# The up projection of a gated MLP: VectorE's order in the first unit, around the span switch and in the last unit, and TensorE's order in the last unit

## The chip, the core and the metric

The kernel runs on one core of a Trainium2 chip. The metric is the device time of one execution in microseconds (us), as a median of several runs. TensorE multiplies matrices into PSUM; VectorE and ScalarE do elementwise work and can read PSUM; GpSimd does elementwise work in SBUF; SyncE issues the DMAs. Each engine runs its own instructions in program order and waits for the others at semaphores.

## What is computed

One decoder layer: pooling mixer and attention, an output projection, and then the gated MLP with a causal depthwise convolution of width 3. The change lies in the first half of the MLP:

```python
h = rmsnorm(x, norm_ffn_pre[l])
up = causal_depthwise_conv(h @ w_up[l], conv_w[l], conv_b[l])
gate, val = up[..., :D_FF], up[..., D_FF:]
f = (jax.nn.silu(gate) * val) @ w_down[l]
```

The sequence has 2048 positions, the model 1024 channels, and D_FF is 2816.

## The kernel before

`phase_up` computes `h @ w_up`, the convolution and `silu(gate) * val`. The columns of D_FF come in 22 blocks of 128 (a block of the gate and the same block of the value together), the positions in two spans of 1024 (`parts`). A **unit** `u` is one block in one span, 44 in all: units 0 to 21 are the first span, 22 to 43 the second. Units 0, 1, 20, 21, 22, 23, 42 and 43 are written out, those between run in a hardware loop of two units a pass. Unit 21 is `ends` (`at_part_end`), unit 22 is `start` without being `first` (`past_part_end`): between them lies the span switch, where the seven right operands of the new span are loaded and split.

A unit is a 2 by 2 block product by Winograd's form of Strassen's method: seven products instead of eight, of sums of the operands' quarters. Left operands are `a11, s1, a12, s2, s4, s3, a22` (weights), right operands number 0 to 6 (rows of h). Every operand is split into a high and a low half of fp32r, and a product is 12 matmuls of 128x128 by 128x512 (four blocks of the contraction, three terms each). ScalarE makes the high halves (`left_half`, `right_half`), VectorE the low ones (`left_low`, one operation of 128x512; `right_low`, one of 128x2048, only at the start and at the span switch). GpSimd makes the sums s1 to s3 of the next unit (`left_sums`) and, every second unit, sums of the finished f (`f_sums`).

TensorE's order within a unit is `UP_ORDER`: s1t1, a12b21, s2t2, s4b22, s3t3, then a11b11 of the next unit (`opening`), then a22t4. Three of them go into the PSUM bank `value_chain` one after the other: s2t2; s3t3 on top of it; a22t4 on top of both. Between them VectorE reads the bank, and TensorE may add the next product only after that:

- `gate_part` (L2205) reads it after s2t2, and s3t3 waits for `gate_part_done`.
- the value's odd sum (L2286 and L2287, the columns of the odd tiles of the value) reads it after s3t3, and a22t4 waits for `value_odd_done` (L2354).
- `value_even` (L2189) reads it after a22t4.

The other steps of VectorE's order in `unit` (L2223): `keep_v` (L2200) after s1t1; `gate_odd` (L2278 to L2280) after s4b22; `shifted(0, ...)` (L2179), the two taps of the gate's convolution, after ScalarE's `tap` (L2139), which itself waits for `gate_odd_done`; `shifted(1, ...)`, the same for the value of the unit before; `f_of` (L2193), the product with the gate's silu; `carried_columns`, two columns from the span before. ScalarE's `keep_q` (L2147) of the next unit stands behind that `tap` in ScalarE's order, and TensorE's a12b21 waits for it. In the last unit VectorE and ScalarE also split the first operands of the down projection, as soon as their load has landed (L2124 to L2129, L2275 to L2285).

TensorE's side of a unit is the function `unit` at L2331, with `product` at L2313. All waits on `product_done` count products through `multiplied` (L1885). At the end of `phase_up` the engines wait for one another (L1930) before `phase_down` begins.

## Time and profile before

| | |
|---|---|
| Median of 3 runs | 2430.19 us (2427.38 to 2430.77) |
| The profiled execution's own time | 2429.78 us |
| Its span | 2428.0 us |
| TensorE matmul busy | 2326.3 us (96%) |
| VectorE busy | 1801.1 us (74%) |
| ScalarE busy | 1217.8 us (50%) |
| GpSimd busy | 1018.9 us (42%) |
| `phase_up` | from about 1125 us to 1994 us of the span |

Busy shares are means over all stages. Times in the rows are microseconds from the start of the span. A matmul's row shows 0.39 us from its start to its end, but matmuls overlap: at full clock one starts every 0.227 us.

### The profile page before, as it was taken

What the parts mean: (1) busy time and instruction counts of PE and PEld (TensorE: products, weight loads), DVE (VectorE), ACT (ScalarE), POOL (GpSimd) and SP (SyncE); (2) the same over time, 40 slices, a digit from 0 to 9 for tenths busy, and PEclk for the clock granted to TensorE, in tenths of its full rate; (3) what the DMA queues carried; (4) which work ended last, traced back from release to release, by engine and by line L of the source; (5) the groups of instructions that cost most, each with busy time, mean ns of one, the idle gap of its engine ahead of it and who ended that gap; (6) DMA issues with size and microseconds to landing.
All of it is one profiled execution on the core that took longest, in us unless ns stands there. A gap on an engine that the chain in (4) does not pass through costs nothing. (4 is left out here: it accounts for less than half of the span.)

```text
span 2428.0 us, 36799 instructions
## 1 busy us (share of the span) xinstructions
PE 2326.3 (96%) x11673; PEld 1948.3 (80%) x11673; DVE 1801.1 (74%) x2126; ACT 1217.8 (50%) x2114; POOL 1018.9 (42%) x758
## 2 busy tenths in 40 slices
PE   8999999989999989996999999989999999999997
PEld 6787887878888888884888888778888878888886
DVE  5434224999999977888999999999999973344575
ACT  4311114879889974555444444544444443342352
POOL 0000002776666653566454555455554521041642
PEclk9999999999999999998999999999999999999999
DMA  6412447153333325777233332633333324455584
GB/s 192 140 47 82 136 130 199 32 138 90 85 90 87 86 64 169 225 220 255 88 108 100 116 102 93 204 110 103 95 108 95 116 95 168 161 176 190 196 307 153
DMA packets 264699, 324.71 MB, mean 134 GB/s; under 512 B 12996, under 2 KB 185980, under 8 KB 259580
## 3 DMA queue, kind: packets, MB, share of 16 engines
q1 hardware_dynamic: 262268, 314.72, 41.8%
q0 software_dynamic: 2304, 8.39, 0.9%
q8 instruction: 69, 1.13, 0.2%
q14 instruction: 58, 0.48, 0.1%
HBM read 213.48 MB, written 109.58 MB: 133 GB/s over the span
## 5 line engine op out<-in xcount | busy, mean ns | idle before, releaser
L810 POOL TENSOR_TENSOR weight<-beta,stick 128x512 f32<-128x512 f32 (+3 forms) x320 | 304.8, 961 | 540.9 <-ACT beta L749 422.7
L2186 DVE SCALAR_TENSOR_TENSOR x<-up_cols,taps,x 128x1024 f32<-128x1024 f32 x174 | 263.9, 1517 | 14.4 <-ACT x L2083 11.4
L861 DVE TENSOR_TENSOR_SCAN stick<-z_ps,stick,beta 128x512 f32<-128x512 f32 x192 | 245.1, 1277 | 13.3 <-ACT z_ps L750 12.1
L535 PE MATMUL out_ps<-hT,w_hi 128*128 128x512 f32 x768 | 239.5, 393 | 2.4 <-DVEq L462 2.4
L2173 DVE TENSOR_TENSOR wu_lo<-wu_sums,wu_hi 128x512 fp32r<-128x512 f32 x175 | 213.3, 1219 | 0.0
L749 ACT ACTIVATE beta<-z_ps 128x512 f32<-128x512 f32 (+3 forms) x320 | 171.4, 536 | 57.5 <-PE z_ps L893 50.4
L2070 ACT ACTIVATE wu_hi<-wu_sums 128x512 fp32r<-128x512 f32 x175 | 109.5, 627 | 161.1 <-PE gate_odd_ps L2316 89.5
L2316 PE MATMUL value_chain_ps<-wide,wu_hi 128*128 128x512 f32 x528 | 177.0, 389 | 2.1 <-DVE up_cols L2208 2.1
L910 PE MATMUL wT_ps<-ident,weight 128*128 128x128 f32 x1088 | 173.3, 275 | 3.1 <-POOL weight L810 3.1
L535 PEld LDWEIGHTS out_ps<-hT,w_hi 128*128 128x128 f32 x768 | 145.0, 189 | 34.6 <-DVEq L462 2.8
L750 ACT ACTIVATE z_ps<-z_ps 128x512 f32<-128x512 f32 (+3 forms) x320 | 172.1, 538 | 0.0
L910 PEld LDWEIGHTS wT_ps<-ident,weight 128*128 128x128 f32 x1088 | 135.4, 141 | 32.0 <-POOL weight L810 4.8
L535 PE MATMUL out_ps<-hT,w_lo 128*128 128x512 f32 x384 | 150.2, 391 | 0.0
L2083 ACT ACTIVATE x<-up_cols,taps 128x1024 f32<-128x1024 f32 x87 | 108.4, 1246 | 78.7 <-DVE up_cols L2280 57.4
L1709 DVE TENSOR_TENSOR down_lo<-down_lo,down_hi 128x1024 fp32r<-128x1024 f32 (+1 forms) x57 | 71.7, 1264 | 95.1 <-ACT down_hi L1627 95.1
L1798 PE MATMUL down_ps<-down_hi 128*128 128x512 f32 x352 | 137.2, 390 | 1.6 <-DVE down_lo L1715 1.6
L2316 PE MATMUL value_chain_ps<-wide,wu_lo 128*128 128x512 f32 x352 | 137.0, 389 | 0.0
L1798 PE MATMUL down_ps<-down_hi,down_lo 128*128 128x512 f32 x352 | 136.9, 389 | 0.0
L1798 PE MATMUL down_ps<-down_lo,down_hi 128*128 128x512 f32 x352 | 136.9, 389 | 0.0
L921 PE MATMUL o_ps<-wT_f,v_f 128*128 128x128 f32 x1024 | 136.1, 276 | 0.0
L921 PEld LDWEIGHTS o_ps<-wT_f,v_f 128*128 128x128 f32 x1024 | 125.3, 193 | 0.0
L2316 PE MATMUL value_chain_ps<-x_t,wu_hi 128*128 128x512 f32 x352 | 111.0, 397 | 13.0 <-DVE up_cols L2287 13.0
(279 smaller groups left out, 6205.4 us busy)
## 6 DMA issues: line engine op xcount, KB each, us to landing
wu_f<-in_w_up SPq DMA_DIRECT2D x44, 512.0 KB, 4.9
bridge<-in_w_up SPq DMA_DIRECT2D x44, 512.0 KB, 5.0
f_scratch<-f_sum SPq DMA_DIRECT2D x88, 256.0 KB, 2.0
down_lo<-f_scratch SPq DMA_DIRECT2D x44, 512.0 KB, 3.4
f_scratch<-x SPq DMA_DIRECT2D x66, 256.0 KB, 2.1
down_b<-in_w_down SPq DMA_DIRECT2D x65, 256.0 KB, 3.9
x_scratch<-x SPq DMA_DIRECT2D x56, 256.0 KB, 2.8
first_head<-qk_scratch SPq DMA_DIRECT2D x24, 512.0 KB, 10.0
```

Of the source, the lines that this page charges most:

```text
L535: m = pe.matmul(out_ps[half + j][:, :], w[slot][:, k, :], hT[h][:, k, j * BANK:(j + 1) * BANK], start=(k == 0 and t == 0), stop=(k == kc - ...
L749: act.activation(beta[u % stick_in][:, 0:w], z_ps[u % bank_ring][:, 0:w], ACT.Sigmoid, scale=scale).then_inc(beta_done, 1)
L750: act.activation(z_ps[u % bank_ring][:, 0:w], z_ps[u % bank_ring][:, 0:w], ACT.Sigmoid, scale=-scale).then_inc(rest_done, 1)
L810: pool.tensor_tensor(weight[v % weight_ring][:, 0:w], beta[v % stick_in][:, 0:w], stick[q % 2][:, at:at + w], ALU.mult).then_inc(weight_do ...
L861: dve.tensor_tensor_scan(stick[q % 2][:, at:at + w][:, ::-1], backwards, beta[u % stick_in][:, 0:w], start, ALU.mult, ALU.bypass).then_inc ...
L910: m = pe.transpose(wT_ps[u % bank_ring][:, b * P:(b + 1) * P], weight[u % weight_ring][:, b * P:(b + 1) * P], c["ident"][:, :])
L921: m = pe.matmul(o_ps[q % 2][:, 0, :], v_f[:, key // P + b, :, :], wT_f[whole_before[u] % wT_ring][:, b, :], start=False, stop=False, skip_ ...
L1798: m = pe.matmul(ps[t][:, :], x[left][:, at:at + P], w, start=(not adds and k == 0 and j == 0), stop=(k == n_k - 1 and j == 2), skip_group_ ...
L2070: act.activation(a_hi[UP_LEFT.index(operand)], left_source(operand, e), ACT.Copy).then_inc(wu_hi_done, 1)
L2173: dve.tensor_tensor(a_lo[i], left_source(operand, e), as_f32(a_hi[i]), ALU.subtract).then_inc(wu_done, 1)
L2186: dve.scalar_tensor_tensor(out=conv[h], in0=cols[:, h, 2 - back:2 - back + span], scalar=column(kind, h, e), in1=conv[h], op0=ALU.mult, op ...
L2316: m = pe.matmul(bank[:, :], w[left][:, k, :], x[right][:, k, :], start=(not adds and k == 0 and t == 0), stop=(k == half - 1 and t == 2), ...
```

## The change

VectorE's value odd sum becomes a helper `value_odd`, and `gate_odd` another. In the units that run through the loop, and in all but four of the written out ones, the order stays. It moves in unit 0, in unit 21, in unit 22 and in unit 43. In unit 43 TensorE's order changes as well: s4b22 runs as two halves of six matmuls, with s3t3 between them, and `UP_LAST_ORDER` says so to the counting of `product_done`.

```diff
+UP_LAST_ORDER = ("s1t1", "a12b21", "s2t2", "s3t3", "s4b22", "a22t4")
...
-            at_the_end = isinstance(u, int) and u == units - 1 and product == "a22t4"
-            return 7 * u + (1 if at_the_end else 2) + UP_ORDER.index(product)
+            order = UP_LAST_ORDER if isinstance(u, int) and u == units - 1 else UP_ORDER
+            return 7 * u + 2 + order.index(product)
...
+                def value_odd(u, e):
+                    dve.wait_ge(product_done, multiplied(u, "s3t3"))
+                    dve.tensor_tensor(tiles_of(1, 1), tiled(value_chain[e]), tiled(v), ALU.add).then_inc(value_odd_done, 1)
+
+                def gate_odd(u, e):
+                    dve.wait_ge(product_done, multiplied(u, "s4b22"))
+                    dve.wait_ge(gate_part_done, u + 1)
+                    dve.tensor_tensor(tiles_of(0, 1), tiled(gate_odd_ps[e]), tiles_of(0, 1), ALU.add).then_inc(gate_odd_done, 1)
...
                         left_low(u + 1, 1 - e, "a11")
                         right_low(part, 6)
+                        shifted(1, 1 - e, value_tap_done, u - 1, value_conv)
+                        carried_columns(u, part, j)
+                        value_odd(u, e)
                         left_low(u + 1, 1 - e, "s1")
-                        convolved(u, part, j, e, pair)
+                        f_of(u - 1, 1 - e, pair - (1 - e))
                         copy_taps(j + 1, 1 - e)
...
                         if first:
                             right_low(part, 5)
+                            gate_part(u, e)
+                            value_odd(u, e)
                         if not last:
                             left_low(u + 1, 1 - e, "s1")
-                        gate_part(u, e)
+                        if not first:
+                            gate_part(u, e)
...
                     if ends:
+                        value_odd(u, e)
                         right_low(part + 1, 1)
...
+                    if last:
+                        value_odd(u, e)
+                    gate_odd(u, e)
...
-                    dve.wait_ge(product_done, multiplied(u, "s3t3"))
-                    dve.tensor_tensor(tiles_of(1, 1), tiled(value_chain[e]), tiled(v), ALU.add).then_inc(value_odd_done, 1)
+                    if not (start or ends or last):
+                        value_odd(u, e)
...
-                def product(bank, left, right, adds=False):
-                    for k in range(half):
+                def product(bank, left, right, adds=False, first=0, end=half):
+                    for k in range(first, end):
...
-                    m.then_inc(product_done, 1)
+                    if end == half:
+                        m.then_inc(product_done, 1)
...
-                    product(gate_odd_ps[e], 4, 4)
+                    product(gate_odd_ps[e], 4, 4, end=half // 2 if last else half)
                     ready(u, "s3", part)
                     pe.wait_ge(gate_part_done, u + 1)
                     product(value_chain[e], 5, 5, adds=True)
-                    if not last:
+                    if last:
+                        product(gate_odd_ps[e], 4, 4, first=half // 2)
+                    else:
                         opening(u + 1, 1 - e, part + 1 if at_part_end(u, part) else part)
```

VectorE in **unit 0**, from the low half of right operand 5 (`x_t_lo`) to the gate's taps (`x<-up_cols,taps,x`). `up_cols<-value_chain_ps,up_v` is `gate_part` where it comes first and the value's odd sum where it comes second, `x_t<-x_t` is the low half of right operand 6. Before:

```order
L2177 TENSOR_TENSOR x_t_lo<-x_t_lo,wide 128x2048
L2173 TENSOR_TENSOR wu_lo<-wu_sums,wu_hi 128x512
L2208 TENSOR_TENSOR up_cols<-value_chain_ps,up_v 128x4x128
L2177 TENSOR_TENSOR x_t<-x_t 128x2048
L2173 TENSOR_TENSOR wu_lo<-bridge,wu_hi 128x512
L2173 TENSOR_TENSOR wu_lo<-wu_sums,wu_hi 128x512
L2280 TENSOR_TENSOR up_cols<-gate_odd_ps,up_cols 128x4x128
L2173 TENSOR_TENSOR wu_lo<-wu_sums,wu_hi 128x512
L2287 TENSOR_TENSOR up_cols<-value_chain_ps,up_v 128x4x128
L2186 SCALAR_TENSOR_TENSOR x<-up_cols,taps,x 128x1024 x2
```

The same stretch of VectorE's order in the changed kernel:

```order
L2179 TENSOR_TENSOR x_t_lo<-x_t_lo,wide 128x2048
L2210 TENSOR_TENSOR up_cols<-value_chain_ps,up_v 128x4x128
L2214 TENSOR_TENSOR up_cols<-value_chain_ps,up_v 128x4x128
L2175 TENSOR_TENSOR wu_lo<-wu_sums,wu_hi 128x512
L2179 TENSOR_TENSOR x_t<-x_t 128x2048
L2175 TENSOR_TENSOR wu_lo<-bridge,wu_hi 128x512
L2175 TENSOR_TENSOR wu_lo<-wu_sums,wu_hi 128x512
L2219 TENSOR_TENSOR up_cols<-gate_odd_ps,up_cols 128x4x128
L2175 TENSOR_TENSOR wu_lo<-wu_sums,wu_hi 128x512
L2188 SCALAR_TENSOR_TENSOR x<-up_cols,taps,x 128x1024 x2
```

The odd sum has moved from the end of the stretch to the third row, directly behind `gate_part`, and s1's low half and right operand 6 now stand behind both.

VectorE in **unit 22**, the first of the second span, from the low half of right operand 6 to the gate's taps; the first `x<-up_cols,taps,x` is the value's taps of unit 21, `x<-x` its f. Before:

```order
L2177 TENSOR_TENSOR x_t<-x_t 128x2048
L2173 TENSOR_TENSOR wu_lo<-wu_sums,wu_hi 128x512
L2186 SCALAR_TENSOR_TENSOR x<-up_cols,taps,x 128x1024 x2
L2215 COPY up_cols<-up_carry 128x2x2
L2198 TENSOR_TENSOR x<-x 128x1024
L2168 TENSOR_SCALAR taps<-cols 128x8
L2173 TENSOR_TENSOR wu_lo<-bridge,wu_hi 128x512
L2173 TENSOR_TENSOR wu_lo<-wu_sums,wu_hi 128x512
L2280 TENSOR_TENSOR up_cols<-gate_odd_ps,up_cols 128x4x128
L2173 TENSOR_TENSOR wu_lo<-wu_sums,wu_hi 128x512
L2287 TENSOR_TENSOR up_cols<-value_chain_ps,up_v 128x4x128
L2186 SCALAR_TENSOR_TENSOR x<-up_cols,taps,x 128x1024 x2
```

The same stretch in the changed kernel:

```order
L2179 TENSOR_TENSOR x_t<-x_t 128x2048
L2188 SCALAR_TENSOR_TENSOR x<-up_cols,taps,x 128x1024 x2
L2226 COPY up_cols<-up_carry 128x2x2
L2214 TENSOR_TENSOR up_cols<-value_chain_ps,up_v 128x4x128
L2175 TENSOR_TENSOR wu_lo<-wu_sums,wu_hi 128x512
L2200 TENSOR_TENSOR x<-x 128x1024
L2170 TENSOR_SCALAR taps<-cols 128x8
L2175 TENSOR_TENSOR wu_lo<-bridge,wu_hi 128x512
L2175 TENSOR_TENSOR wu_lo<-wu_sums,wu_hi 128x512
L2219 TENSOR_TENSOR up_cols<-gate_odd_ps,up_cols 128x4x128
L2175 TENSOR_TENSOR wu_lo<-wu_sums,wu_hi 128x512
L2188 SCALAR_TENSOR_TENSOR x<-up_cols,taps,x 128x1024 x2
```

The same twelve rows in another order: the odd sum stands in fourth place instead of eleventh, s1's low half has moved behind it, and only one operation is left between `gate_odd` and the gate's taps.

VectorE in **unit 43**, the last one, from `gate_part` to `value_even`; `wu_lo<-wu_lo,wu_hi` and `wu_lo<-wu_f,wu_hi` are the down projection's first low halves. Before:

```order
L2208 TENSOR_TENSOR up_cols<-value_chain_ps,up_v 128x4x128
L2277 TENSOR_TENSOR wu_lo<-wu_lo,wu_hi 128x1024
L2280 TENSOR_TENSOR up_cols<-gate_odd_ps,up_cols 128x4x128
L2285 TENSOR_TENSOR wu_lo<-wu_f,wu_hi 128x512
L2287 TENSOR_TENSOR up_cols<-value_chain_ps,up_v 128x4x128
L2186 SCALAR_TENSOR_TENSOR x<-up_cols,taps,x 128x1024 x2
L2191 TENSOR_TENSOR up_cols<-value_chain_ps,up_q 128x4x128
```

In the changed kernel:

```order
L2210 TENSOR_TENSOR up_cols<-value_chain_ps,up_v 128x4x128
L2289 TENSOR_TENSOR wu_lo<-wu_lo,wu_hi 128x1024
L2214 TENSOR_TENSOR up_cols<-value_chain_ps,up_v 128x4x128
L2219 TENSOR_TENSOR up_cols<-gate_odd_ps,up_cols 128x4x128
L2297 TENSOR_TENSOR wu_lo<-wu_f,wu_hi 128x512
L2188 SCALAR_TENSOR_TENSOR x<-up_cols,taps,x 128x1024 x2
L2193 TENSOR_TENSOR up_cols<-value_chain_ps,up_q 128x4x128
```

The odd sum has moved ahead of `gate_odd` and of the second low half, but not ahead of the first.

## Rows read from the trace of the kernel before

**Rows 1.** The page's busy time of the whole span, TensorE

```profile
PE 2326.3 (96%) x11673; PEld 1948.3 (80%) x11673; DVE 1801.1 (74%) x2126; ACT 1217.8 (50%) x2114; POOL 1018.9 (42%) x758
```

**Rows 2.** Engines by stretch: stretch, its length, busy times (instructions), granted clock, DMA

```profile
1540.00:1610.00 70.00, 58.60 (x247) 46.99 (x246) 66.87 (x66) 36.37 (x42) 30.44 (x16) 0.95 0.51 170
1586.70:1590.60 3.90, 3.90 (x9) 3.04 (x10) 3.87 (x3) 0.69 (x2) 3.82 (x3) 0.50 0.36 134
1610.00:1900.00 290.00, 290.00 (x1281) 240.23 (x1280) 275.65 (x289) 134.16 (x185) 150.06 (x93) 1.00 0.33 104
...
1989.90:1992.90 3.00, 3.00 (x8) 1.86 (x6) 1.44 (x2) 1.06 (x1) 0.00 (x0) 0.52 0.00 0
```

**Rows 3.** TensorE's waits, 1110 to 2010 us: total, times, longest

```profile
PE value_chain_ps L2316 <- DVE up_cols L2287: 13.0, 4, 6.4
```

**Rows 4.** Timeline of TensorE, units 0 and 1: start, length, idle before and releaser

```profile
1148.55 0.47 PE L2316 MATMUL value_chain_ps<-wide,wu_hi 128*128 128x512 f32 x1 [0.27 <-DVE up_cols L2208]
...
1155.26 0.70 PE L2316 MATMUL value_chain_ps<-x_t,wu_hi 128*128 128x512 f32 x2 [1.00 <-DVE up_cols L2287]
...
1168.96 0.39 PE L2316 MATMUL value_chain_ps<-wide,wu_hi 128*128 128x512 f32 x1
```

**Rows 5.** Timeline of VectorE, units 0 and 1

```profile
1147.73 0.68 DVE L2208 TENSOR_TENSOR up_cols<-value_chain_ps,up_v 128x512 f32<-128x512 f32 x1
1148.33 3.06 DVE L2177 TENSOR_TENSOR x_t<-x_t 128x2048 fp32r<-128x2048 f32 x1
...
1166.59 0.68 DVE L2208 TENSOR_TENSOR up_cols<-value_chain_ps,up_v 128x512 f32<-128x512 f32 x1
```

**Rows 6.** Timeline of TensorE at the span switch, units 21 to 23

```profile
1558.29 0.70 PE L2316 MATMUL value_chain_ps<-x_t,wu_hi 128*128 128x512 f32 x2 [2.93 <-DVE up_cols L2287]
...
1563.85 0.61 PE L2316 MATMUL gate_even_ps<-wide,wu_hi 128*128 128x512 f32 x2
...
1586.64 1.19 PE L2316 MATMUL value_chain_ps<-x_t,wu_hi 128*128 128x512 f32 x2 [6.37 <-DVE up_cols L2287]
...
1591.33 0.40 PE L2316 MATMUL value_odd_ps<-wide,wu_hi 128*128 128x512 f32 x1
...
1602.25 0.39 PE L2316 MATMUL value_chain_ps<-wide,wu_hi 128*128 128x512 f32 x1
```

**Rows 7.** Timeline of VectorE at the span switch

```profile
1558.40 2.91 DVE L2186 SCALAR_TENSOR_TENSOR x<-up_cols,taps,x 128x1024 f32<-128x1024 f32 x2 [0.26 <-ACT x L2083]
1561.23 2.29 DVE L2177 TENSOR_TENSOR wide<-wide 128x2048 fp32r<-128x2048 f32 x1
...
1577.74 2.60 DVE L2186 SCALAR_TENSOR_TENSOR x<-up_cols,taps,x 128x1024 f32<-128x1024 f32 x2
...
1586.42 3.91 DVE L2186 SCALAR_TENSOR_TENSOR x<-up_cols,taps,x 128x1024 f32<-128x1024 f32 x2
...
1593.94 4.26 DVE L2186 SCALAR_TENSOR_TENSOR x<-up_cols,taps,x 128x1024 f32<-128x1024 f32 x2 [0.21 <-ACT x L2083]
...
1601.34 0.68 DVE L2208 TENSOR_TENSOR up_cols<-value_chain_ps,up_v 128x512 f32<-128x512 f32 x1
```

**Rows 8.** Timeline of ScalarE at the span switch: the gate's tap and `keep_q`

```profile
1584.90 1.24 ACT L2083 ACTIVATE x<-up_cols,taps 128x1024 f32<-128x1024 f32 x1 [10.31 <-DVE up_cols L2280]
...
1586.57 0.58 ACT L2080 ACTIVATE up_q<-gate_even_ps 128x512 f32<-128x512 f32 x1
```

**Rows 9.** Timeline of VectorE, unit 43

```profile
1985.48 1.23 DVE L2277 TENSOR_TENSOR wu_lo<-wu_lo,wu_hi 128x1024 fp32r<-128x1024 f32 x1 [4.25 <-ACT wu_hi L2126]
...
1993.01 0.69 DVE L2191 TENSOR_TENSOR up_cols<-value_chain_ps,up_q 128x512 f32<-128x512 f32 x1 [1.64 <-PE value_chain_ps L2316]
```

**Rows 10.** Timeline of ScalarE, unit 43: silu, and the down stage's first instruction

```profile
1991.40 1.06 ACT L2149 ACTIVATE x<-x 128x1024 f32<-128x1024 f32 x1 [2.77 <-DVE x L2186]
1994.01 1.25 ACT L1679 ACTIVATE x<-up_cols,taps 128x1024 f32<-128x1024 f32 x1 [1.55 <-PEq L1930]
```

**Rows 11.** Timeline of TensorE, unit 43: a22t4

```profile
1988.65 0.70 PE L2316 MATMUL value_chain_ps<-x_t,wu_hi 128*128 128x512 f32 x2 [2.71 <-DVE up_cols L2287]
```

More of the change, by code:

```diff
@@ L2215, in carried_columns @@
                         dve.tensor_copy(cols[:, :, 0:2].unsqueeze(3), carry[:, :, :, bass.ds(j, 1)]).then_inc(carried, 1)
-                def convolved(u, part, j, e, pair):
-                    shifted(1, 1 - e, value_tap_done, u - 1, value_conv)
-                    carried_columns(u, part, j)
-                    f_of(u - 1, 1 - e, pair - (1 - e))
                 def unit(u, part, j, e, pair):
@@ L2277, in unit @@
                         dve.tensor_tensor(down["lo"][:, 0:a["d"]], as_f32(down["lo"][:, 0:a["d"]]), as_f32(down["hi"][:, 0:a["d"]]), ALU.subtract)
-                    dve.wait_ge(product_done, multiplied(u, "s4b22"))
-                    dve.wait_ge(gate_part_done, u + 1)
-                    dve.tensor_tensor(tiles_of(0, 1), tiled(gate_odd_ps[e]), tiles_of(0, 1), ALU.add).then_inc(gate_odd_done, 1)
+                    if last:
+                        value_odd(u, e)
+                    gate_odd(u, e)
                     if not last:
```

## The prediction

> **What bounds the kernel now.** Read in this order: busy times of the page, engines by stretch, TensorE's waits, then the timelines of the engines at the places that the change touches. Over the whole span TensorE is the busy engine, 96% [rows 1]. Inside `phase_up` it waits for the value's odd sum four times, 13.0 us in all [rows 3]: 1.00 us in unit 0 [rows 4], 2.93 in unit 21 and 6.37 in unit 22 [rows 6], 2.71 in unit 43 [rows 11]. These four places are what the change moves. In the loops TensorE has no gap: busy 290.00 of 290.00 us from 1610 to 1900, with 12 matmuls, a product, in 290.00 / 1281 x 12 = 2.72 us [rows 2]. So whatever TensorE loses or gains before a loop stays in the time.
>
> The question is what ends last at each place. From 1540 to 1610 us, the span switch, VectorE is busy 66.87 of 70 us and TensorE 58.60 [rows 2]: there VectorE is the bound, and a wait of TensorE is only TensorE being early for a queue that has no hole. The reader is to see that in VectorE's timeline: between the gate's taps of unit 21 at 1558.40 and `gate_part` of unit 23 at 1601.34 the one wait of any size is 0.21 us, for ScalarE [rows 7]. And TensorE's s3t3 of unit 23 starts at 1602.25 [rows 6], 0.23 us after that `gate_part` ends (1601.34 + 0.68 = 1602.02), where the release itself takes 0.14 us, as in unit 0 from 1147.73 + 0.68 to 1148.55 [rows 4, 5]. All lead is used up there, and from then on TensorE runs without a gap.
>
> **The change, part by part.** No instruction is added or removed; halving s4b22 in unit 43 keeps its 12 matmuls. Only order and waits change.
>
> *Unit 0.* `gate_part` takes the place of s1's low half, 0.60 us earlier (rows 1147.73 and 1148.33 lie 0.60 apart), so at 1147.13, and VectorE is free at 1147.73 [rows 5]. s3t3 loses its wait of 0.27 us and a slow first matmul: it starts about 0.4 us sooner than 1148.55 [rows 4] and ends 2.72 + 0.2 us later, near 1151.1. VectorE now stands still for it from 1147.73 to about 1151.15, **3.4 us**, where it had work before. Queued behind are s1's low half and right operand 6. The odd sum runs 1151.15 to 1151.75, s1 to 1152.35, operand 6 takes 3.06 us [rows 5], so to 1155.4, and a22t4, which needs operand 6 too, starts at 1155.55 instead of 1155.26 [rows 4]: one wait has taken the place of the other, 0.3 us longer. The rest of VectorE's queue is late by the 3.4 us, and by about 0.1 us more because the gate's taps follow `gate_odd` more closely. `gate_part` of unit 1 moves from 1166.59 to 1170.1 and ends at 1170.8; s3t3 of unit 1, at 1168.96 before without a wait [rows 4], starts at about 1170.95. That is **+2.0 us**. After it VectorE has caught up, and nothing gives TensorE the time back before unit 21. Ends: 0, if unit 1 hid all of it, and +3.5, if all of VectorE's stop came through. I take the sum of the rows.
>
> *Unit 21.* The odd sum moves into a hole of VectorE's queue (it waits there for right operand 1), so a22t4 loses its 2.93 us [rows 6] and runs that much earlier. Next is a12b21 of unit 22, at 1563.85 [rows 6], which needs right operand 2; that is ready at 1561.23 + 2.29 = 1563.52 [rows 7], and operand 2 stands behind the gate's taps, which wait for ScalarE at 1558.40 before and after. TensorE waits there instead, and VectorE goes on as before: **0**. The cover is VectorE's queue up to 1602; without it the 2.93 us would be gained.
>
> *Unit 22.* The value's taps move up by the 0.60 us of s1's low half, to 1577.14, and end at 1579.75 [rows 7]; the odd sum follows the small copy, 1579.9 to 1580.6, and a22t4 starts at 1580.75 instead of 1586.64, 5.9 us sooner. But the twelve operations of the stretch are the same ones, so VectorE's queue gains nothing. It loses a little: `gate_odd` now stands behind the odd sum, some 0.5 us later, and ScalarE's tap with it, from 1584.90 to 1585.4, ending at 1586.65 [rows 8]; the gate's taps, at 1586.42 before, start at about 1586.8 [rows 7]. So `gate_part` of unit 23 ends at 1602.4 and s3t3 starts at 1602.55 instead of 1602.25: **+0.3 us**. TensorE's lead goes elsewhere on the way: s1t1 ends at 1586.2, a12b21 of unit 23 waits for `keep_q` (1586.57 + 0.5 + 0.58 = 1587.65) [rows 8], and with three products from 1587.8 TensorE is at s3t3 at 1596.0 and waits 6.4 us. Ends: -4.6 us (below) and +1.0, if the tap runs later still.
>
> *TensorE's clock there.* After the wait of 6.37 us at 1586.64 the next product took until 1591.33, 4.69 us instead of 2.72, with a granted clock of 0.50, which is 1.2 of 2.4 GHz, from 1586.70 to 1590.60 [rows 2, 6]. Before, that fell where VectorE was the bound, and cost nothing. Now the long wait ends at s3t3 of unit 23, from where on TensorE has no slack: 4.69 - 2.72 = **+2.0 us** stay. Ends: 0, if the clock holds, and 2.0.
>
> *Unit 43.* VectorE's split for the down projection, which waits for a load, starts at 1985.48 as before; the odd sum takes the next place, 1.15 us after it (1.23 less the 0.08 by which operations overlap, as in [rows 5]), and ends at 1987.3, so a22t4 starts at about 1987.45 instead of 1988.65 [rows 9, 11]. s4b22's second half runs under that wait, and only 1.2 of the 2.71 us go. What is late next is the gate: `gate_odd` comes 0.60 us later, and with it tap, taps and silu, which then ends at 1991.40 + 0.60 + 1.06 = 1993.06 [rows 10]. `value_even`, last before (1993.01 + 0.69 = 1993.70) [rows 9], is done earlier, at 1992.7. The down stage began 0.31 us after the last engine, at 1994.01 [rows 10], and now begins at 1993.4: **-0.6 us**. Ends: -1.2, if silu doesn't count, and +0.6, if the gate's delay alone comes through.
>
> The sum is 2.0 + 0 + 0.3 + 2.0 - 0.6 = +3.7 us on the profiled execution's 2429.78 us, so 2433.5. The median of the runs is 0.4 us above that execution: **2433.9 us**, 0.15% more. A measurement can tell about 0.2%, 4.9 us, from no change, so this counts as no change.
>
> **A rule against this reading.** The Trainium skill, Perfetto Trace Analysis, section Identifying the Most-Contended Engine, says to take the engine with the highest occupancy and to free that one first; over the whole span that is TensorE, and by it the sum would be -13 us or more (the first rival). Its next section, Optimization Strategy, grants that the most contended engine can change over time; the stretch from 1540 to 1610 us bears that out, 66.87 against 58.60 [rows 2].
>
> **The rivals.**
> *Faster: the waits simply go.* TensorE is the bound everywhere, VectorE absorbs its stops, and the four waits leave: 13.0 us [rows 3] and the slow product, 2.0 us, so 2430.2 - 15 = 2415 us. For it: the four waits are real and their releaser is the instruction that moves. Against it: VectorE's queue without a hole to 1601.34 [rows 7]. Chance 0.14.
> *VectorE gets the shared port back.* Two pairs of taps take 3.91 and 4.26 us against 2.60 where nothing disturbs them [rows 7], while GpSimd is busy 3.82 of 3.90 us [rows 2]; with the low halves between them VectorE loses some 4.6 us up to 1601.34. If GpSimd's work came to lie elsewhere, s3t3 of unit 23 would come 4.3 us sooner, its wait would be short and the clock hold: 2.0 - 4.3 - 0.6 = -2.9, 2427.3 us. The Trainium skill, SBUF — State Buffer, section SBUF: two separate sides, says that GpSimd and a VectorE operation with two SBUF inputs exclude each other for a whole instruction, so it counts what meets what. Against it: GpSimd starts its sums when unit 21's f is done, which moves by the same half microsecond as VectorE's queue. Chance 0.05.
> *The clock holds at unit 23*: 2431.9 us. Chance 0.13.
> *Slower: the clock falls in unit 1 too.* a22t4 of unit 0 and s3t3 of unit 1 each wait nearly 2 us. After the wait of 2.71 us in unit 43 the granted clock was 0.52 from 1989.90 on [rows 2, 11], after the 2.93 us of unit 21 the next two products took 1563.85 - 1558.29 = 5.56 us, full rate [rows 6]. If it falls, 2.0 us more: 2435.9 us, over the bound together with the other terms. It decides from a granted clock of about half in unit 0's a22t4 or unit 1's s3t3; the upper end of unit 0's stop would do the same. Chance 0.28.
> *The change doesn't do what it says* only in unit 43, where the odd sum can't pass the split that waits for a load; that is in the sum.
>
> **How the numbers follow.** The forecast has 0.40. With the held clock and the shared port, no change has 0.40 + 0.13 + 0.05 = 0.58, slower 0.28, faster 0.14. The forecast's own range is 2431 to 2436 us. The range for 8 in 10 goes from the port's case less half the scatter of the runs shown (2427.3 - 1.7, so 2425) to the slower case with unit 0's upper end (2435.9 + 1.5, so 2438); outside stays the fast rival.
>
> **What would show it.** Right: in unit 0 VectorE idles some 3.4 us before the odd sum, and TensorE waits at a22t4 for a low half of 128x2048 and nearly 2 us at s3t3 of unit 1. Around 1587 TensorE's waits of 2.93 and 6.37 us are gone, new ones stand at a12b21 of units 22 and 23 and 6 us at s3t3 of unit 23, for `gate_part`, with a half clock behind. In unit 43 the wait is about 1.5 us, and the down stage follows silu. Wrong: s3t3 of unit 23 within few microseconds of TensorE's own arrival, or VectorE's queue with a hole between the two marks at the switch.

## The result, and the profile after

| | before | after |
|---|---|---|
| Median of 7 runs each | 2427.82 us (2426.25 to 2432.52) | 2436.89 us (2433.29 to 2438.72) |
| The profiled execution's own time | 2429.78 us | 2438.72 us |
| Its span | 2428.0 us | 2437.0 us |
| `phase_up`, first matmul to the down stage's first | 868.79 us | 875.39 us |

The change is slower: the ratio of the two kernels' times, taken over all these runs, is 1.0030, with a 95% interval of 1.0019 to 1.0042, which is +7.3 us (4.6 to 10.2); the two medians alone lie 9.1 us apart. Of the 9.0 us between the two spans 6.60 lie in `phase_up`, 2.14 ahead of it and 0.26 behind it, where the two programs are the same. Those parts scatter: over the eleven profiles of this study `phase_up` began between 1120.50 and 1129.34 us. So profiles are compared here within `phase_up`, from its first matmul, and the times of the runs decide the rest.

TensorE's and VectorE's busy times on the page of the changed kernel:

```profile
PE 2333.8 (96%) x11673; PEld 1954.4 (80%) x11673; DVE 1801.7 (74%) x2126; ACT 1217.2 (50%) x2114; POOL 1020.7 (42%) x758
```

The same instructions as in [rows 1], but TensorE is busy 7.5 us longer: the same matmuls took longer, and the rows below show where its clock was low. TensorE's waits of the changed kernel from 1110 to 2010 us (total, times, longest), those that the change moved:

```profile
PE value_chain_ps L2328 <- DVE up_cols L2210: 10.6, 3, 6.5
...
PE down_ps L1798 <- PEq L1932: 2.9, 1, 2.9
PE gate_even_ps L2328 <- DVE wide L2179: 2.4, 1, 2.4
PE value_chain_ps L2328 <- DVE up_cols L2214: 2.0, 2, 1.5
PE gate_even_ps L2328 <- ACT up_q L2082: 1.3, 1, 1.3
```

The odd sum (now L2214) kept TensorE 13.0 us before [rows 3] and keeps it 2.0 us now. But `gate_part` (L2210) keeps it 10.6 us instead of 2.1, right operand 2 2.4 us, `keep_q` 1.3 us and the end of the stage 2.9 us. The waits moved to the next thing in VectorE's queue. One by one, in TensorE's timeline of the changed kernel (start, length, idle before and releaser):

```profile
1157.32 0.70 PE L2328 MATMUL value_chain_ps<-x_t,wu_hi 128*128 128x512 f32 x2 [0.91 <-issue]
...
1174.36 0.77 PE L2328 MATMUL value_chain_ps<-wide,wu_hi 128*128 128x512 f32 x1 [3.16 <-DVE up_cols L2210]
...
1570.12 1.19 PE L2328 MATMUL gate_even_ps<-wide,wu_hi 128*128 128x512 f32 x2 [2.41 <-DVE wide L2179]
...
1587.25 0.70 PE L2328 MATMUL value_chain_ps<-x_t,wu_hi 128*128 128x512 f32 x2 [0.48 <-DVE up_cols L2214]
...
1594.29 0.71 PE L2328 MATMUL gate_even_ps<-wide,wu_hi 128*128 128x512 f32 x2 [1.32 <-ACT up_q L2082]
...
1609.18 0.76 PE L2328 MATMUL value_chain_ps<-wide,wu_hi 128*128 128x512 f32 x1 [6.47 <-DVE up_cols L2210]
...
1996.85 0.70 PE L2328 MATMUL value_chain_ps<-x_t,wu_hi 128*128 128x512 f32 x2 [1.48 <-DVE up_cols L2214]
...
2002.77 0.47 PE L1798 MATMUL down_ps<-wu_hi 128*128 128x512 f32 x1 [2.94 <-PEq L1932]
```

In order: unit 0's a22t4 (right operand 6 came last), s3t3 of unit 1, a12b21 of unit 22, a22t4 of unit 22, a12b21 of unit 23, s3t3 of unit 23, a22t4 of unit 43, the down stage. Against [rows 4, 6, 11] the long waits have moved from a22t4 to the two s3t3 that stand ahead of a loop. What the wait does to TensorE's clock is in the engines by stretch (length, busy times, granted clock, DMA):

```profile
1174.40:1177.00 2.60, 2.60 (x6) 2.09 (x7) 2.60 (x4) 0.10 (x1) 1.27 (x2) 0.50 0.00 0
1570.10:1574.00 3.90, 3.88 (x11) 3.08 (x12) 3.90 (x3) 3.90 (x4) 3.27 (x1) 0.59 0.23 86
1609.20:1613.00 3.80, 3.80 (x9) 3.02 (x10) 3.73 (x4) 1.24 (x1) 1.86 (x2) 0.50 0.00 0
1996.80:2000.20 3.40, 2.97 (x12) 2.17 (x12) 2.50 (x4) 1.24 (x1) 0.00 (x0) 1.00 0.00 0
```

Behind the waits of 3.16 us (unit 1) and 6.47 us (unit 23) the granted clock is 0.50, which is 1.2 of 2.4 GHz, and behind the 2.41 us at a12b21 of unit 22 it is 0.59. Behind the 1.48 us in unit 43 it is 1.00, where it was 0.52 in [rows 2]. From s3t3 of unit 1 to that of unit 2 the kernel before takes 19.04 us and the changed one 20.55; from unit 23 to unit 24 they take 19.05 and 21.55.

The balance of `phase_up`, by marks that both traces have (s3t3's first matmul in each unit, counted from the stage's first):

| stretch | before | after | difference |
|---|---|---|---|
| start to s3t3 of unit 1 | 43.72 | 46.98 | +3.26 |
| to s3t3 of unit 2 | 19.04 | 20.55 | +1.51 |
| to s3t3 of unit 23 (loop, span switch) | 414.25 | 414.27 | +0.02 |
| to s3t3 of unit 24 | 19.05 | 21.55 | +2.50 |
| to s3t3 of unit 42 (loop) | 342.72 | 342.72 | 0.00 |
| to the down stage | 30.01 | 29.32 | -0.69 |
| sum | 868.79 | 875.39 | +6.60 |

At the span switch, where 9.3 us of TensorE's waits for the odd sum went down to 0.5, the time between the marks is the same to 0.02 us, which is less than the scatter of that stretch (0.3 us, below).

### The profile page after: what moved, and what is told of

It reads as the page before. It is cut to its first block and busy times, and to the rows that moved or that the text cites. A ratio compares the mean times of both kernels' runs of the same rounds, so it can differ in the third digit from the quotient of the medians.

```text
span 2437.0 us, 36799 instructions
## 1 busy us (share of the span) xinstructions
PE 2333.8 (96%) x11673; PEld 1954.4 (80%) x11673; DVE 1801.7 (74%) x2126; ACT 1217.2 (50%) x2114; POOL 1020.7 (42%) x758
## 5 line engine op out<-in xcount | busy, mean ns | idle before, releaser
L2328 PE MATMUL value_chain_ps<-wide,wu_hi 128*128 128x512 f32 x528 | 178.8, 393 | 10.6 <-DVE up_cols L2210 10.6
L2328 PEld LDWEIGHTS value_chain_ps<-wide,wu_hi 128*128 128x128 f32 x528 | 100.0, 189 | 32.6 <-DVE wu_lo L2175 10.4
```

The costliest lines, as they stand in the source:

```text
L2328: m = pe.matmul(bank[:, :], w[left][:, k, :], x[right][:, k, :], start=(not adds and k == 0 and t == 0), stop=(k == half - 1 and t == 2), ...
```

## Experiments

The table collects what each kernel's profile shows between the same marks, and its time against its own runs of the kernel before. From unit 24 to unit 42 all take 342.7 us, and the kernels before and after the same 361.76 us from unit 2 to 21, so the column from 2 to 23 is about the switch. Three kernels have the order of before there: before, e1_unit0 and e3_last, with 414.25, 414.59 and 414.34, so that 0.3 us is the scatter of this column. The diffs are against the kernel before, or against the kernel that the text names; lines that only take a moved operation from its old place are left out of some of them.

| kernel | start to unit 1 | unit 1 to 2 | 2 to 23 | 23 to 24 | 42 to down | `phase_up` | ratio of times (95%) |
|---|---|---|---|---|---|---|---|
| before | 43.72 | 19.04 | 414.25 | 19.05 | 30.01 | 868.79 | |
| after | 46.98 | 20.55 | 414.27 | 21.55 | 29.32 | 875.39 | 1.0030 (1.0019 to 1.0042) |
| e1_unit0 | 46.49 | 21.98 | 414.59 | 19.04 | 28.67 | 873.49 | 1.0021 (1.0009 to 1.0034) |
| e2_unit22 | 43.73 | 19.04 | 414.30 | 20.86 | 30.08 | 870.73 | 1.0012 (1.0001 to 1.0022) |
| e3_last | 43.77 | 19.04 | 414.34 | 19.04 | 29.41 | 868.31 | 1.0001 (0.9991 to 1.0011) |
| e4_fill | 46.99 | 19.17 | 414.49 | 19.18 | 29.29 | 871.84 | 1.0018 (1.0008 to 1.0028) |
| e5_light | 43.81 | 19.04 | 413.09 | 20.99 | 29.95 | 869.60 | 1.0009 (1.0000 to 1.0018) |
| e6_unit21 | 43.68 | 19.04 | 414.80 | 19.04 | 28.74 | 868.02 | 1.0005 (0.9996 to 1.0014) |
| e7_hole | 43.84 | 19.04 | 412.82 | 19.14 | 30.30 | 867.86 | 1.0004 (0.9995 to 1.0013) |
| e8_best | 43.86 | 19.04 | 413.95 | 19.04 | 27.83 | 866.44 | 0.9994 (0.9985 to 1.0002) |
| e9_best_fill | 43.67 | 19.04 | 413.28 | 19.16 | 27.83 | 865.69 | 0.9993 (0.9984 to 1.0002) |

### The parts alone

**e1_unit0** is the kernel before with the change's order in unit 0 and nowhere else.

```diff
                         if first:
                             right_low(part, 5)
+                            gate_part(u, e)
+                            value_odd(u, e)
                         if not last:
                             left_low(u + 1, 1 - e, "s1")
-                        gate_part(u, e)
+                        if not first:
+                            gate_part(u, e)
...
-                    dve.wait_ge(product_done, multiplied(u, "s3t3"))
-                    dve.tensor_tensor(tiles_of(1, 1), tiled(value_chain[e]), tiled(v), ALU.add).then_inc(value_odd_done, 1)
+                    if not (first):
+                        value_odd(u, e)
```

> Only unit 0's order is changed (gate_part and the odd sum ahead of s1's low half). Theory: VectorE's stop of 3.7 us before the odd sum is what costs; s3t3 of unit 1 starts about 3.2 us later after the start of phase_up than before and then runs partly at half clock, so the time rises by 4.5 to 5 us, and the span switch and unit 43 keep their waits of 2.9, 6.4 and 2.7 us. Rival (the cost sits at the span switch, unit 0 costs only its 0.3 us at a22t4): the time rises by less than 1 us.

TensorE's s3t3 of unit 1 and a22t4 of unit 22 in its timeline:

```profile
1166.99 0.77 PE L2324 MATMUL value_chain_ps<-wide,wu_hi 128*128 128x512 f32 x1 [3.17 <-DVE up_cols L2210]
...
1587.18 1.19 PE L2324 MATMUL value_chain_ps<-x_t,wu_hi 128*128 128x512 f32 x2 [6.34 <-DVE up_cols L2214]
```

The new wait of 3.17 us ahead of s3t3 of unit 1 is there, and the 6.34 us at the switch have stayed. s3t3 of unit 1 starts 2.77 us later than before, and the way to unit 2 takes 21.98 us, 2.94 more, at half clock. `phase_up` is 4.70 us longer, and the time by 5.1 us (2.2 to 8.3). The order in unit 0 is the larger part of the loss, and a part of it is the clock.

**e2_unit22** is the kernel before with the order of unit 22 alone.

```diff
                         right_low(part, 6)
+                        shifted(1, 1 - e, value_tap_done, u - 1, value_conv)
+                        carried_columns(u, part, j)
+                        value_odd(u, e)
                         left_low(u + 1, 1 - e, "s1")
-                        convolved(u, part, j, e, pair)
+                        f_of(u - 1, 1 - e, pair - (1 - e))
```

> Only unit 22's order is changed (the odd sum behind the value's taps). Theory: VectorE is the bound there, so a22t4 of unit 22 runs about 6 us sooner and s3t3 of unit 23 starts where it did, within 0.5 us, after a wait of about 6 us, and runs at a granted clock of about half: the time rises by 2 to 3 us. Rival (TensorE is the bound): the 6.4 us go and the time falls by 5 us or more.

TensorE's a22t4 of unit 22, a12b21 and s3t3 of unit 23 in its timeline:

```profile
1580.51 0.70 PE L2322 MATMUL value_chain_ps<-x_t,wu_hi 128*128 128x512 f32 x2 [0.48 <-DVE up_cols L2214]
...
1587.54 0.70 PE L2322 MATMUL gate_even_ps<-wide,wu_hi 128*128 128x512 f32 x2 [1.30 <-ACT up_q L2082]
...
1602.45 0.76 PE L2322 MATMUL value_chain_ps<-wide,wu_hi 128*128 128x512 f32 x1 [6.47 <-DVE up_cols L2210]
```

The wait of 6.37 us [rows 6] is 0.48, and a22t4 runs 6 us sooner; all of it stands again ahead of s3t3 of unit 23, 6.47 us, which comes 414.30 us after s3t3 of unit 2 where it was 414.25. Behind it the clock is at half, and unit 24 comes 1.81 us late. The reading by which removed waits are removed time expected this run to be faster; it is slower.

**e3_last** is the kernel before with unit 43's orders alone, VectorE's and TensorE's.

```diff
+                    if last:
+                        value_odd(u, e)
+                    gate_odd(u, e)
...
-                    product(gate_odd_ps[e], 4, 4)
+                    product(gate_odd_ps[e], 4, 4, end=half // 2 if last else half)
...
-                    if not last:
+                    if last:
+                        product(gate_odd_ps[e], 4, 4, first=half // 2)
+                    else:
```

> Only unit 43 is changed (VectorE's odd sum ahead of gate_odd, TensorE's fourth product in two halves). Theory: TensorE's wait falls from 2.7 to about 1.5 us, but the down stage now waits for silu; it starts 0.6 to 0.7 us sooner, and the time falls by that, which can't be told from no change. Rival (a22t4 sets the start of the down stage): it starts 1.2 us sooner or more, with the slow product gone up to 2.8 us.

From unit 42 to the down stage it takes 29.41 us, 0.60 less than before. In the time that is not distinguishable from none. The three parts add up: 4.70 + 1.94 - 0.48 = 6.16 us of `phase_up` against 6.60 for the change, and their ratios of the times to 1.0034 against 1.0030. What is left for unit 21's part is near nothing. That they add up so closely is in part chance, since e1_unit0's 4.70 holds 2.94 us of the clock in unit 1, where the change has 1.51, and 1.34 us less than before from unit 42 to the down stage, where its order is that of before.

### The clock

**e4_fill** is the changed kernel with matmuls that nobody reads in TensorE's two new waits, into a bank that is free and started anew by the next product.

```diff
+FILLED = {1: 12, 23: 26}
...
                     ready(u, "s3", part)
+                    if isinstance(u, int) and u in FILLED:
+                        pe.wait_ge(v_done, u)
+                        for _ in range(FILLED[u]):
+                            pe.matmul(value_last[1 - e][:, :], a_hi[5][:, 0, :], x_hi[5][:, 0, :], start=True, stop=True)
                     pe.wait_ge(gate_part_done, u + 1)
```

> The change, with 12 matmuls ahead of s3t3 in unit 1 and 26 in unit 23, into a bank that is free there; nothing reads their result. They fill TensorE's waits for gate_part. Theory (the clock falls behind the long waits and that is paid, since TensorE has no slack from there on): s3t3 of unit 1 and of unit 23 take 2.7 us each at full clock, and the time is 3 to 4 us below the change's, 3 to 4 us above that of before. Rival (the low clock behind these waits costs nothing): the time stays that of the change, or rises if the matmuls delay s3t3.

s3t3 of units 1 and 23 in its TensorE timeline:

```profile
1171.72 0.50 PE L2330 MATMUL value_chain_ps<-wide,wu_hi 128*128 128x512 f32 x1 [0.34 <-DVE up_cols L2212]
...
1605.38 0.50 PE L2330 MATMUL value_chain_ps<-wide,wu_hi 128*128 128x512 f32 x1 [0.52 <-DVE up_cols L2212]
```

And the stretches behind them, by engine:

```profile
1171.70:1177.00 5.30, 5.28 (x23) 4.40 (x24) 5.30 (x6) 1.77 (x2) 3.26 (x3) 1.00 0.00 0
1605.40:1611.00 5.60, 5.60 (x25) 4.63 (x26) 5.60 (x6) 1.77 (x2) 3.27 (x3) 1.00 0.00 0
```

The granted clock is 1.00 at both places, and the next units come after 19.17 and 19.18 us. s3t3 of unit 1 starts where it starts in the changed kernel (46.99 and 46.98 us), and the marks 2 to 23 hold: the fillers change little but the clock. `phase_up` is 3.55 us shorter than the changed kernel's. The ratio of the times, 1.0018 against 1.0030, says some 3 us as well, but with intervals that overlap; it is 4.4 us (1.9 to 6.8) above before, where 3 to 4 were expected. So of its 6.60 us about 4 are the clock, 1.51 + 2.50 by the marks, and the rest is VectorE's stop in unit 0, +3.26, less what unit 43 gives.

### What bounds the span switch

**e5_light** has the order of unit 22 and a VectorE that does less there: right operand 6 of the second span is split in one of its four blocks.

```diff
-                def right_low(part, operand):
+                def right_low(part, operand, blocks=half):
...
-                        right_low(part, 6)
+                        right_low(part, 6, 1)
```

> Unit 22's order alone, and VectorE's queue ahead of it 1.6 us shorter: of right operand 6 of the second span only one of four blocks gets its low half (128x512 instead of 128x2048), the other three keep the full value as their low half, so that part of the products is computed from other numbers. Nothing of TensorE is taken away. Theory (VectorE's queue sets s3t3 of unit 23): s3t3 of unit 23 starts 1.5 to 1.7 us sooner than with unit 22's order alone, counted from s3t3 of unit 2, its wait falls from 6.5 to about 4.9 us, and the time is some 1.5 us lower. Rival (TensorE's own order or ScalarE sets it): s3t3 of unit 23 starts where it did.

s3t3 of unit 23 in its TensorE timeline:

```profile
1600.47 0.77 PE L2323 MATMUL value_chain_ps<-wide,wu_hi 128*128 128x512 f32 x1 [6.49 <-DVE up_cols L2211]
```

Counted from s3t3 of unit 2, as expected, s3t3 of unit 23 comes 1.21 us sooner than in e2_unit22 (413.09 against 414.30), less than the 1.5 to 1.7. The rest was lost ahead of the place: VectorE's low half of right operand 1, which waits for a load, starts 0.17 us later here and takes 2.98 us instead of 2.77. Counted from s3t3 of unit 22, behind that load, it comes after 26.52 us, where e2_unit22 has 28.12: 1.60 us less, all of what VectorE was relieved of (0.69 us for the split instead of 2.28). VectorE is the bound. The expectation of a shorter wait was a slip: the odd sum comes 1.6 us sooner too, TensorE moves up with it, and the wait stays at 6.49 us.

**e6_unit21** is the kernel before with the order of unit 21 alone.

```diff
                     if ends:
+                        value_odd(u, e)
                         right_low(part + 1, 1)
```

> Only unit 21's order is changed (the odd sum ahead of right operand 1). Theory: TensorE's wait of 2.6 to 2.9 us at a22t4 goes and comes back as one of 2.3 to 2.7 us at a12b21 of unit 22, for the low half of right operand 2; s3t3 of unit 23 starts within 0.4 us of before, and the time is the same. Rival (the wait simply goes): the time falls by 2.5 us or more.

a12b21 and a22t4 of unit 22 in its TensorE timeline:

```profile
1562.50 0.70 PE L2322 MATMUL gate_even_ps<-wide,wu_hi 128*128 128x512 f32 x2 [2.38 <-DVE wide L2179]
...
1585.52 1.19 PE L2322 MATMUL value_chain_ps<-x_t,wu_hi 128*128 128x512 f32 x2 [4.73 <-DVE up_cols L2214]
```

The 2.93 us at a22t4 of unit 21 [rows 6] came back as 2.38 us at a12b21 of unit 22, for right operand 2. There is no gain: 414.80 us from unit 2 to 23, 0.55 more than before where up to 0.4 was expected. One thing is to be seen at its end, in its timelines of VectorE (`gate_part` of unit 23) and TensorE (s3t3):

```profile
1600.20 0.68 DVE L2210 TENSOR_TENSOR up_cols<-value_chain_ps,up_v 128x512 f32<-128x512 f32 x1
...
1602.12 0.39 PE L2322 MATMUL value_chain_ps<-wide,wu_hi 128*128 128x512 f32 x1
```

`gate_part` is over at 1600.20 + 0.68 = 1600.88, but s3t3 starts only at 1602.12, without a wait: TensorE's slow products in unit 22 (s3t3 4.29 us, a22t4 5.26) have become the bound. Before, the two engines reached that point together: a22t4 ended at 1591.33, and four products of 2.72 us later it was 1602.2, with s3t3 at 1602.25 [rows 6]. The half clock there was free before by a tenth of a microsecond, not by several: in e1_unit0 and e3_last, with the order of before, a22t4 of unit 22 took 5.25 and 5.11 us instead of 4.69, and TensorE came last.

**e7_hole** puts the gate's odd sum and the value's into unit 21's hole, ahead of the split that waits for right operand 1.

```diff
                     if ends:
+                        gate_odd(u, e)
+                        value_odd(u, e)
                         right_low(part + 1, 1)
```

> Only unit 21's order is changed, and gate_odd moves too: gate_odd, then the odd sum, both ahead of right operand 1, where VectorE waits for a load. Theory: VectorE's queue loses up to 1.2 us there, and the gate's tap of ScalarE comes sooner, so that the wait before the gate's taps goes as well; s3t3 of unit 23 starts 0.6 to 1.5 us sooner than before. Rival (the queue isn't the bound, or the load moves with it): less than 0.3 us.

VectorE's queue is filled where it stood still, and s3t3 of unit 23 comes 1.43 us sooner (412.82 us after unit 2's). It is the one order at the switch that moves the mark. The time is not distinguishable from before's.

### A version that beats the changed kernel

**e8_best** is e7_hole, with unit 43 in another way: TensorE's order as before, the odd sum at once behind s3t3, and the down projection's splits behind the gate's taps on VectorE and behind the gate's tap on ScalarE.

```diff
                     tap(0, e, gate_tap_done)
+                    if last:
+                        act.wait_ge(start_in, 16)
...
                     shifted(0, e, gate_tap_done, u, gate_conv)
+                    if last:
+                        dve.wait_ge(start_hi_done, 1)
+                        dve.tensor_tensor(down["lo"][:, 0:a["d"]], as_f32(down["lo"][:, 0:a["d"]]), as_f32(down["hi"][:, 0:a["d"]]), ALU.subtract)
+                        dve.wait_ge(start_hi_done, 2)
+                        dve.tensor_tensor(down["lo"][:, a["d"]:], down["b_f"], as_f32(down["hi"][:, a["d"]:]), ALU.subtract)
```

> Units 0 and 22 as before, unit 21 with gate_odd and the odd sum ahead of right operand 1, and in unit 43, with TensorE's order of before: VectorE's odd sum directly behind s3t3, the down projection's two low halves behind the gate's taps, and ScalarE's tap ahead of its high halves. Theory: s3t3 of unit 23 0.6 to 1.5 us sooner; in unit 43 TensorE's wait at a22t4 falls to about 0.8 us, and the down stage starts 1.8 to 2.3 us sooner than before counted from s3t3 of unit 43; the time falls by 2.5 to 3.5 us, about 0.1%. Rival (the end of unit 43 waits for something else): the down stage starts less than 1 us sooner.

a22t4 of units 22 and 43 and the down stage's first product in its TensorE timeline:

```profile
1583.22 1.19 PE L2323 MATMUL value_chain_ps<-x_t,wu_hi 128*128 128x512 f32 x2 [4.73 <-DVE up_cols L2214]
...
1984.25 0.70 PE L2323 MATMUL value_chain_ps<-x_t,wu_hi 128*128 128x512 f32 x2 [0.88 <-DVE up_cols L2214]
...
1989.28 0.47 PE L1798 MATMUL down_ps<-wu_hi 128*128 128x512 f32 x1 [2.07 <-PEq L1932]
```

From unit 42 to the down stage it takes 27.83 us, 2.18 less than before: the wait that VectorE's split for the down projection had caused [rows 9, 11] is 0.88 us, without s4b22 being cut. Some 1.3 us of this is the clock behind a22t4, since e1_unit0 and e6_unit21, with the order of before in unit 43 and a clock that held, take 28.67 and 28.74. At the switch only 0.30 us of e7_hole's 1.43 are left, where 0.6 to 1.5 were expected, since s3t3 and a22t4 of unit 22 took 4.42 and 5.25 us and TensorE came last, as in e6_unit21.

**e9_best_fill** adds 18 matmuls that nobody reads ahead of a22t4 of unit 22.

```diff
+FILLED = 22
...
                     ready(u, "a22", part)
+                    if isinstance(u, int) and u == FILLED:
+                        pe.wait_ge(v_done, u)
+                        for _ in range(18):
+                            pe.matmul(value_last[1 - e][:, :], a_hi[6][:, 0, :], x_hi[6][:, 0, :], start=True, stop=True)
                     pe.wait_ge(value_odd_done, u + 1)
```

> The version of e8_best with 18 matmuls ahead of a22t4 in unit 22, into a bank that is free there, whose result nothing reads. Theory: they keep the clock up through TensorE's wait, a22t4 of unit 22 takes 2.7 us instead of up to 5.2, TensorE is back at s3t3 of unit 23 before VectorE, and from s3t3 of unit 2 to s3t3 of unit 23 it takes 412.6 to 413.2 us (before: 414.25); phase_up is 3 to 4 us shorter than before, and the time lies 3 to 4 us below, 0.12 to 0.16%. Rival (VectorE's queue sets s3t3 of unit 23 whatever TensorE's clock): the stretch takes what it took in e8_best, 413.95 us.

The fillers, a22t4 of unit 22 and s3t3 of unit 23 in its TensorE timeline:

```profile
1583.25 4.24 PE L2367 MATMUL value_odd_ps<-x_t,wu_hi 128*128 128x512 f32 x18
...
1589.70 1.22 PE L2325 MATMUL value_chain_ps<-x_t,wu_hi 128*128 128x512 f32 x2 [2.21 <-DVE up_cols L2216]
...
1605.33 0.47 PE L2325 MATMUL value_chain_ps<-wide,wu_hi 128*128 128x512 f32 x1 [0.18 <-DVE up_cols L2212]
```

VectorE is the bound again at s3t3 of unit 23 (0.18 us of wait), and `phase_up` is 865.69 us, 3.10 less than before and 9.70 less than the changed kernel. The fillers did not hold the clock: they end 2.2 us ahead of a22t4, which starts at a granted clock of 0.50 and takes 4.38 us. The mark comes 413.28 us after unit 2's, just outside what was expected. Both of the last two kernels are clearly faster than the changed one; against the kernel before, 0.9994 and 0.9993 with intervals up to 1.0002, no gain is shown, where 2.5 to 4 us were expected.

## Why the prediction was right, and where its size was wrong

The forecast was 2433.9 us, +3.7, with a chance of 0.58 for no change; the time is 2436.9 us, inside the range of 2425 to 2438, and slower by 0.3%, which had 0.28. The case that came is the slower rival, "the clock falls in unit 1 too", on top of a term that was too small. That forecast and time lie only 3.0 us apart is partly luck: the forecast stands on a median before of 2430.19 us, which seven runs put at 2427.82, and the change by the ratio is +7.3 us, twice the +3.7.

- **Unit 0: the step that failed, by its size.** Forecast +2.0 for s3t3 of unit 1, measured +3.26, near the upper end of +3.5. VectorE's timeline of the changed kernel, from `gate_part` of unit 0 to that of unit 1:

```profile
1149.38 0.68 DVE L2210 TENSOR_TENSOR up_cols<-value_chain_ps,up_v 128x512 f32<-128x512 f32 x1
1153.72 0.69 DVE L2214 TENSOR_TENSOR up_cols<-value_chain_ps,up_v 128x512 f32<-128x512 f32 x1 [3.67 <-PE value_chain_ps L2328]
...
1154.93 2.28 DVE L2179 TENSOR_TENSOR x_t<-x_t 128x2048 fp32r<-128x2048 f32 x1
1157.13 1.78 DVE L2175 TENSOR_TENSOR wu_lo<-bridge,wu_hi 128x512 fp32r<-128x512 f32 x1
...
1161.58 3.63 DVE L2188 SCALAR_TENSOR_TENSOR x<-up_cols,taps,x 128x1024 f32<-128x1024 f32 x2
...
1173.53 0.68 DVE L2210 TENSOR_TENSOR up_cols<-value_chain_ps,up_v 128x512 f32<-128x512 f32 x1
```

  and GpSimd's sum s1 beside it:

```profile
1155.16 3.20 POOL L2041 TENSOR_TENSOR wu_sums<-wu_f 128x512 f32<-128x512 f32 x1 [11.34 <-DVE wu_lo L2175]
```

  In the trace before, GpSimd's sum s1, and VectorE's low half behind right operand 6 and the gate's taps:

```profile
1147.95 1.29 POOL L2039 TENSOR_TENSOR wu_sums<-wu_f 128x512 f32<-128x512 f32 x1 [6.38 <-DVE wu_lo L2173]
...
1151.31 0.68 DVE L2173 TENSOR_TENSOR wu_lo<-bridge,wu_hi 128x512 fp32r<-128x512 f32 x1
...
1155.03 3.23 DVE L2186 SCALAR_TENSOR_TENSOR x<-up_cols,taps,x 128x1024 f32<-128x1024 f32 x2
```

  VectorE stands still for 3.67 us (forecast 3.4), as told. But `gate_part` of unit 1 comes 46.15 us after the stage's start where the working had 1170.1 - 1125.24 = 44.86: 1.29 us more. Of this 0.43 is the odd sum's later start, since s3t3 of unit 0 did not start 0.4 us sooner but 0.09 later: TensorE was still in s4b22, which runs there at a granted clock of 0.50 and took 4.66 us here, 4.33 in e1_unit0 and 5.02 in e2_unit22. So this part is scatter: in e1_unit0, with the same order, s3t3 did start 0.37 us sooner, and s3t3 of unit 1 came 2.77 us late and not 3.26. The rest is company: the low half behind right operand 6 takes 1.78 us instead of 0.68, +1.10, and the gate's taps 3.63 instead of 3.23, +0.40, against -0.78 for right operand 6 itself, 2.28 instead of 3.06 [rows 5]; 0.14 lies in gaps. Moving s1's low half moved GpSimd's s1 sum, which waits for it, and it now meets other operations of VectorE. The sum takes 3.20 us, where 1.29 is what it took before. e1_unit0 repeats these durations (1.77, 3.63 and 3.20 us); no run moves GpSimd's sum alone, so that it is the cause is read from the rows. The Trainium skill, SBUF — State Buffer, section SBUF: two separate sides, says that a GpSimd operation that reads SBUF and a VectorE operation with two SBUF inputs exclude each other for a whole instruction; the trace agrees: right operand 6 ends at 1157.21, the sum 1.15 us later at 1158.36, and the low half 0.55 us after the sum, where they take 1.29 and 0.68 us undisturbed. The working took the order of one queue and left its neighbours where they were.

- **The clock in unit 1: a rival, and it came.** Forecast as a case of +2.0 us with a chance of 0.28; +1.51 in the changed kernel, +2.94 in e1_unit0, +0.13 with the wait filled. Its mark was a granted clock of about half in s3t3 of unit 1, and it is 0.50. The chance had been set for a wait of nearly 2 us, and the wait was 3.16.

- **Unit 21: right.** Forecast 0; the wait came back at a12b21 of unit 22 for right operand 2, as told, 2.41 us. e6_unit21 has it alone, without gain.

- **Unit 22: right.** Forecast +0.3, measured +0.02 from unit 2 to unit 23, and +0.05 in e2_unit22. The waits came where they were put: 1.32 us for `keep_q` (ScalarE's tap ran later by the odd sum), 6.47 us at s3t3 of unit 23 (forecast 6.4). The queue ran through without a hole, as these rows of the changed kernel's VectorE show, which answer to [rows 7]:

```profile
1593.28 4.09 DVE L2188 SCALAR_TENSOR_TENSOR x<-up_cols,taps,x 128x1024 f32<-128x1024 f32 x2 [0.36 <-ACT x L2085]
...
1600.98 4.24 DVE L2188 SCALAR_TENSOR_TENSOR x<-up_cols,taps,x 128x1024 f32<-128x1024 f32 x2 [0.21 <-ACT x L2085]
...
1608.35 0.68 DVE L2210 TENSOR_TENSOR up_cols<-value_chain_ps,up_v 128x512 f32<-128x512 f32 x1
```

- **The clock at unit 23: right, but larger.** Forecast +2.0, which was its own upper end, measured +2.50 (s3t3 took 5.18 us, where the working had the 4.69 of before), and 1.81 and 1.94 in e2_unit22 and e5_light. e4_fill takes it away by keeping TensorE busy, so it is the clock and not the product.

- **Unit 43: right by the steps told, in size by luck.** Forecast -0.6, measured -0.69, and -0.60 in e3_last. These rows of the changed kernel's VectorE and ScalarE answer to [rows 9, 10]:

```profile
1994.88 1.23 DVE L2289 TENSOR_TENSOR wu_lo<-wu_lo,wu_hi 128x1024 fp32r<-128x1024 f32 x1 [4.22 <-ACT wu_hi L2128]
1996.02 0.68 DVE L2214 TENSOR_TENSOR up_cols<-value_chain_ps,up_v 128x512 f32<-128x512 f32 x1
...
2001.40 1.06 ACT L2151 ACTIVATE x<-x 128x1024 f32<-128x1024 f32 x1 [2.77 <-DVE x L2188]
2002.75 1.24 ACT L1679 ACTIVATE x<-up_cols,taps 128x1024 f32<-128x1024 f32 x1 [0.29 <-PEq L1932]
```

  The odd sum stands behind the split for the down projection, a22t4 waits 1.48 us (forecast 1.5), and the stage ends with silu, 2002.46, 0.29 us ahead of ScalarE's next instruction. Not foreseen: TensorE then waits 2.94 us for the down stage, whose first products run at a granted clock of 0.57 from 2002.80 to 2006.80 where it was 1.00 before. That cost little, since TensorE waited 1.17 us for VectorE a little later in the kernel before.

  The size is luck, since it hangs on the clock of the one trace before. There `value_even` ended the stage [rows 9], behind an a22t4 at low clock [rows 2]. These rows of e1_unit0, whose unit 43 has the order of before, show the same place with a clock that held (a22t4, then silu and the down stage's first instruction on ScalarE):

```profile
1989.87 0.69 PE L2324 MATMUL value_chain_ps<-x_t,wu_hi 128*128 128x512 f32 x2 [2.63 <-DVE up_cols L2214]
...
1992.62 1.06 ACT L2151 ACTIVATE x<-x 128x1024 f32<-128x1024 f32 x1 [2.77 <-DVE x L2188]
1993.97 1.24 ACT L1679 ACTIVATE x<-up_cols,taps 128x1024 f32<-128x1024 f32 x1 [0.29 <-PEq L1932]
```

  Silu ends the stage there too, and from unit 42 to the down stage it takes 28.67 us (28.74 in e6_unit21). Against these the change's 29.32 is 0.6 us more, the delay of the gate alone, which was the prediction's other end.

- **The rivals.** That the waits simply go, 2415 us, is refuted by e2_unit22 alone. The shared port's case did not show: the taps at the switch take 4.09 and 4.24 us, as before. That the clock holds behind a long wait at unit 23 did not come; it held where fillers took the wait's place.

By terms: 3.7 + 1.26 (unit 0) + 1.51 (clock in unit 1) - 0.28 (unit 22) + 0.50 (clock at unit 23) - 0.09 (unit 43) = 6.60 us. By the ratio the time moved by 7.3 (4.6 to 10.2). The clock's terms and unit 43's differ by a microsecond or more from profile to profile (below), so the sum of one pair of profiles could not be expected to agree more closely.

## What to carry to other kernels

A wait of the busiest engine is worth something only if the engine that it waits for has a hole to give: look at that engine's queue from the wait to the next point where the two meet, and if there is no hole, the wait only changes its place. The place matters even when the sum stays, for TensorE's clock can fall behind a wait. At the switch, where VectorE came nearly as late, the slow products cost between nothing and 0.6 us; ahead of a loop without slack they cost their full 1.5 to 2.9 us. Where such a wait can't be avoided, matmuls into a free bank can keep the clock: they did where they ended 0.3 to 0.5 us ahead of the next product (e4_fill), and did not where they ended 2.2 us ahead of it (e9_best_fill). A hole in the slower queue, as in unit 21 here, is where an operation should be moved to: in e7_hole that brought the next mark 1.43 us forward, though its time shows no gain.
